# Encoder block on 8 cores: the first stage's steps placed by a table of times, token squares as TensorE products, casts shared by two engines

## The edit

Each step of the first stage gets a time in turns (`TURN1`), and every engine's list is sorted by these times. The sum of squares of a token comes from TensorE: the token columns as weights and as moving operand (`G`), of which VectorE takes the diagonal (`diag`). So the squares of the tokens on ScalarE and their products with ones go. VectorE casts the first half of a block, ScalarE the second. The squares of the latents go from GpSimd to ScalarE. The query latents' product is a step of its own (`cq`). All products but `G` share three PSUM areas of two banks; `G` has two single banks. There are four input buffers for three, and the first two loads stand ahead of the weights' load. Queries come 0.8 turns apart. The stage after also waits for the last query.

```diff
-    xs1 = [sb("xs%d" % i, [128, 4, TB], F32) for i in range(3)]
+    xs1 = [sb("xs%d" % i, [128, 4, TB], F32) for i in range(4)]
-    sqx = [sb("sqx%d" % i, [128, 4, TB], BF16) for i in range(2)]
+    dg1 = sb("dg", [128, 4, 128], F32)
-    P1_ITERATIONS = 19
-    q_at = {2: [0], 3: [1], 4: [2], 5: [3, 4], 6: [5, 6], 7: [7, 8], 8: [9, 10], 9: [11], ...
+    TURN1 = {'cast': -1.1, 'G': -0.25, 'diag': 0.0, 'c': 0.05, 'rstd': 0.2, 'craw': 0.3, 'sqq': 0.3, 'q': 0.35, 'qsum': 0.4, 'cq': 0.45, 'qroot': 0.45, 'sqc': 0.5, 'cqraw': 0.6, 'qscale': 0.6, 'krope': 0.7, 'sums': 0.85, 'cqsq': 0.9, 'roots': 1.0, 'qrope': 1.25, 'tq': 1.4, 'ckt': 1.5, 'cqT': 1.5, 'qt': 1.55, 'tr': 1.55, 'cqf': 1.55, 'ckvn': 1.7, 'krs': 1.7, 'ks': 1.85, 'ksq': 1.95, 'ksum': 2.05, 'kadd': 3.05, 'rkl': 3.25, 'rkT': 3.45, 'rk': 3.45}
+    def when1(kind, i):
+        if kind in ("x", "cast"):
+            return i // 2 + TURN1["cast"]
+        if kind in ("ks", "ksq", "ksum"):
+            return i // 2 + 0.45 * (i % 2) + TURN1[kind]
+        if kind in ("q", "sqq", "qsum", "qroot", "qscale", "qrope", "tq", "qt"):
+            return 0.8 * i + 3 + TURN1[kind]
+        if kind in ("kadd", "rkl", "rk", "rkT"):
+            return 4 * i + 3 + TURN1[kind]
+        return i + TURN1[kind]
...
+    order1 = steps1({"G": 16, "c": 16, "cq": NOB, "tr": 16, "cqT": NOB, "ks": 32, "q": 16, "tq": 16, "rk": 4})
+    ring1 = {e: r for r, e in enumerate(e for e in order1 if e[0] != "G")}
     def rp(*e):
-        return ps4[2 + ring1[e] % 2]
+        return ps4[ring1[e] % 3]
+    def gram1(b):
+        return bank(6 + b % 2)
...
+    def attention_may_start(engine):
+        engine.wait_ge("rkT", 3)
+        engine.wait_ge("qt", 15)
...
-            p.tensor_tensor(out=sqc[:], in0=craw[b % 2][:], in1=craw[b % 2][:], op=ALU.mult).then_inc(*C.inc("sqc", b))
...
+        columns(0)
+        columns(1)
         sp.e.dma_start(out=wcf[:].rearrange("p a b -> p (a b)"), in_=wcd).then_inc(*C.inc("w_c", "in", 16))
...
-                    m = mm_group(pe, sums1(t)[:, j:j + 1], [(sqx[k // 4][:, k % 4, j * 128:(j + 1) * 128], ones_bf[:, 0:1]) for k in range(8)])
+                    x = [xgb[t % 2][:, k, j * 128:(j + 1) * 128] for k in range(8)]
+                    m = mm_group(pe, gram1(t)[:, j * 128:(j + 1) * 128], [(xk, xk) for xk in x])
...
-            a.activation(out=sqx[n % 2][:], in_=xs1[n % 3][:], func=AF.Square).then_inc(*C.inc("sqx", n))
+            a.copy(out=xgb[b % 2][:, 4:8, :], in_=xs1[n % 4][:]).then_inc(*C.inc("xg1", n))
...
+        def latent_squares(b):
+            a.activation(out=sqc[:], in_=craw[b % 2][:], func=AF.Square).then_inc(*C.inc("sqc", b))
...
-            v.tensor_copy(out=xgb[(n // 2) % 2][:, 4 * (n % 2):4 * (n % 2) + 4, :], in_=xs1[n % 3][:]).then_inc(*C.inc("xg", n))
+            v.tensor_copy(out=xgb[b % 2][:, 0:4, :], in_=xs1[n % 4][:]).then_inc(*C.inc("xg0", n))
+        def token_sums(b):
+            dve.wait_ge("G1_ps", b)
+            v.tensor_tensor(out=dg1[:], in0=gram1(b).rearrange("p (j c) -> p j c", j=4), in1=identf[:].unsqueeze(1).broadcast_to([128, 4, 128]),
+                            op=ALU.mult).then_inc(*C.inc("ssx", (b, 0)))
+            dve.wait_ge("ssx", (b, 0))
+            v.tensor_reduce(out=rstd_tm[:, 4 * b:4 * b + 4], in_=dg1[:], op=ALU.add, axis=AXX).then_inc(*C.inc("ssx", (b, 1)))
```

More of the change, by code:

```diff
@@ L373, in build_nc @@
     ks1 = sb("ks1", [128, 4, 8, 16], F32)
-    rkT = [S2[:, i, :] for i in range(2)]
-    rsT = S2[0:16, 2, :]
+    rkT = [S2[:, i, :] for i in range(4)]
+    rsT = S2[0:16, 4, :]
     rs2 = sb("rs2", [128, 64], F32)
-    P1_ITERATIONS = 19
[L378 to L400, removed]
@@ new lines, in when1, with steps1 @@
+    def when1(kind, i):
[8 more added lines that the diff above has]
+        return i + TURN1[kind]
+    def steps1(counts, extra=()):
+        return [e for w, e in sorted([(when1(kind, i), (kind, i)) for kind, n in counts.items() for i in range(n)] + list(extra),
+                                     key=lambda z: (z[0], z[1][1]))]
@@ L479, in q_rope @@
             p.tensor_tensor(out=qn[:, :, 80:96], in0=qa1[:, :, 16:32], in1=qb1[:, :, 16:32], op=ALU.add).then_inc(*C.inc("qrope", t))
[L481 to L486, removed]
+        for kind, i in steps1({"krope": 16, "ckt": 16, "qrope": 16}):
+            {"krope": key_rope, "ckt": latents, "qrope": q_rope}[kind](i)
     def sp_p1(sp):
@@ L490, in columns @@
             b, k = n // 2, 4 * (n % 2)
[L491 to L495, removed]
+            if n >= 4:
+                sp.wait_ge("xg%d" % (n % 2), n - 4)
+            sp.e.dma_start(out=xs1[n % 4][:], in_=xT[k * 128:(k + 4) * 128, b * TB:(b + 1) * TB].rearrange("(k p) c -> p k c", p=128)).then_inc(
+                *C.inc(XSEM[n % 4], n, 16))
+        columns(0)
+        columns(1)
         sp.e.dma_start(out=wcf[:].rearrange("p a b -> p (a b)"), in_=wcd).then_inc(*C.inc("w_c", "in", 16))
-        for n in range(3):
+        for n in range(2, 4):
             columns(n)
         sp_setup_late(sp)
-        for n in range(3, 32):
+        for n in range(4, 32):
             columns(n)
-            if n in (19, 27):
-                store_rk(sp, n // 8 - 2)
-            if n == 22:
+            if n == 23:
+                store_rk(sp, 0)
+            if n == 25:
                 sp_norms(sp, 0)
                 sp_norms(sp, 1)
-        store_rk(sp, 2)
-        store_rk(sp, 3)
+        for g in range(1, 4):
+            store_rk(sp, g)
     def store_rk(sp, g):
         sp.wait_ge("rkT", g)
-        sp.e.dma_start(out=rkd[g * 128:(g + 1) * 128, :], in_=rkT[g % 2]).then_inc(*C.inc("rkd", g, 16))
+        if g:
+            sp.wait_ge("rkd", g - 1)
+        sp.e.dma_start(out=rkd[g * 128:(g + 1) * 128, :], in_=rkT[g]).then_inc(*C.inc("rkd", g, 16))
         if g == 0:
@@ L518, in free1 @@
         def free1(e):
-            if ring1[e] < 2:
+            if ring1[e] < 3:
                 return
-            kind, t = inring1[ring1[e] - 2]
+            kind, t = inring1[ring1[e] - 3]
             if kind == "tr":
@@ L526, in free1, with tokens, columns @@
             else:
-                pe.wait_ge(*{"cq": ("cqf", t), "ks": ("ksq", t), "q": ("qr", t), "tq": ("qt", t), "rk": ("rkT", t)}[kind])
+                pe.wait_ge(*{"c": ("craw", t), "cq": ("craw", ("q", t)), "cqT": ("cqf", t), "ks": ("ksq", t), "q": ("qr", t), "tq": ("qt", t),
+                             "rk": ("rkT", t)}[kind])
+        def tokens(b):
+            pe.wait_ge("xg0", 2 * b)
+            pe.wait_ge("xg1", 2 * b + 1)
+        def columns(b, out, n0, w):
+            tokens(b)
+            pe.wait_ge("setup", "wc")
+            for j in range(4):
+                at = (j // 2) * 512 + (j % 2) * w
+                m = mm_group(pe, out[:, at:at + w], [(xgb[b % 2][:, k, j * 128:(j + 1) * 128], wc[:, k, n0:n0 + w]) for k in range(8)])
+            return m
         pe.wait_ge("setup", "ident")
@@ L533, in pe_p1 @@
                 free1(e)
[L534 to L547, removed]
-                for j in range(4):
-                    m = mm_group(pe, sums1(t)[:, j:j + 1], [(sqx[k // 4][:, k % 4, j * 128:(j + 1) * 128], ones_bf[:, 0:1]) for k in range(8)])
-                m.then_inc(*C.inc("ss_ps", t))
+            if kind == "G":
+                tokens(t)
+                if t >= 2:
+                    pe.wait_ge("ssx", (t - 2, 1))
+                for j in range(4):
+                    x = [xgb[t % 2][:, k, j * 128:(j + 1) * 128] for k in range(8)]
+                    m = mm_group(pe, gram1(t)[:, j * 128:(j + 1) * 128], [(xk, xk) for xk in x])
+                m.then_inc(*C.inc("G1_ps", t))
+            elif kind == "c":
+                columns(t, rp(*e), 256, 160).then_inc(*C.inc("c_ps", t))
+            elif kind == "cq":
+                columns(t, rp(*e), 0, 256).then_inc(*C.inc("c_ps", ("q", t)))
             elif kind == "tr":
@@ L558, in pe_p1 @@
                 m.then_inc(*C.inc("tr_ps", t))
-            elif kind == "cq":
+            elif kind == "cqT":
                 pe.wait_ge("cqt", t)
@@ L602, in root, with cast @@
             return a.activation(out=x, in_=x, func=AF.Exp, scale=-0.5, bias=eps_t[:, bias:bias + 1])
[L604 to L607, removed]
-            a.activation(out=sqx[n % 2][:], in_=xs1[n % 3][:], func=AF.Square).then_inc(*C.inc("sqx", n))
+        def cast(n):
+            act.wait_ge(XSEM[n % 4], n)
+            b = n // 2
+            if b >= 2:
+                act.wait_ge("c_ps", b - 2)
+                act.wait_ge("G1_ps", b - 2)
+                if b - 2 < NOB:
+                    act.wait_ge("c_ps", ("q", b - 2))
+            a.copy(out=xgb[b % 2][:, 4:8, :], in_=xs1[n % 4][:]).then_inc(*C.inc("xg1", n))
         def rstd_block(b):
-            act.wait_ge("ss_ps", b)
+            act.wait_ge("ssx", (b, 1))
             s = slice(4 * b, 4 * b + 4)
-            a.activation(out=rstd_tm[:, s], in_=sums1(b), func=AF.Ln, scale=1.0 / D, bias=eps_t[:, 0:1]).then_inc(*C.inc("rstd_ln", b))
```

(175 more changed lines are left out.)

8 lines of the change are left out of this document (1 added, 7 removed).

## The program it belongs to

```python
h = rms_norm(x, g_mix)                      # x * rsqrt(mean(x*x) + eps) * g, 1024 wide
proj = h @ w_in
c_q, c_kv, k_rope, ... = split(proj)        # 256, 128 and 32 columns: the first stage
q = (rms_norm(c_q, g_q_a) @ w_q_b)          # 8 heads of 96
kv = (rms_norm(c_kv, g_kv_a) @ w_kv_b)      # 8 heads of 64 + 64
q = rms_norm(q, g_qn); k = rms_norm([k_nope, k_rope], g_kn)
# rope on the last 32 of q and k; then attention over 8192 keys, retention,
# gates, output projections, residual, and a SwiGLU feed-forward
```

## The kernel as it stood

| what | before |
|---|---|
| median of 3 timed runs | 2401.74 us (2399.6 to 2588.42) |
| the profiled execution, its own time | 2392.24 us |
| span of its slowest core (core 3) | 2390.7 us |
| whole span, busy: PE, DVE, ACT, POOL | 89%, 40%, 60%, 30% |
| 100 to 280 us, busy us: PE, DVE, ACT, POOL | 95.90, 109.71, 119.08, 110.44 of 180 |
| 100 to 280 us, granted TensorE clock, DMA share | 0.72, 0.41 |
| 0 to 35 us, busy us: PE, DVE, ACT, POOL | 9.48, 16.19, 10.27, 0.87 |
| 280 to 318 us, busy us: PE, DVE, ACT, POOL | 18.91, 21.60, 17.80, 15.11 |
| 318 to 340 us, DMA share | 0.94 |
| first product of attention (L1054) starts | 318.4 us |
| longest piece of the chain of waits up to 345 us | DMA rkb<-rkd, 12.74 us from 323.1 us |

### Its profile

How to read it: one execution, slowest core, us unless ns; L and a number is a source line. 1 busy time by engine, 2 the same in 40 slices (tenths; PEclk the granted TensorE clock), 3 DMA queues, 4 the chain that set the end, 5 groups by cost and what they waited for, 6 DMA issues and landing times.

```text
span 2390.7 us, 48219 instructions; the slowest of 8 cores (2371.7 to 2390.7 us)
## 1 busy us (share of the span) xinstructions
PE 2137.1 (89%) x18074; PEld 1144.3 (48%) x18074; DVE 944.8 (40%) x1385; ACT 1422.5 (60%) x1677; POOL 710.6 (30%) x817
## 2 busy tenths in 40 slices
PE   3655669999999999999999898887999799999999
PEld 1333425556555555556555444444444344444444
DVE  5556654234232423143303445663333431322313
ACT  4666648999999999999999634553112321011010
POOL 1456633630045301454100155674000001101110
PEclk8667779999999999999999999998999999999999
DMA  6334354443345535353722700004211524522436
GB/s 176 106 107 138 113 107 93 64 67 63 54 75 69 90 38 98 38 107 32 130 28 81 154 6 19 1 16 76 47 32 18 119 41 40 49 27 29 47 38 161
DMA packets 230849, 166.94 MB, mean 70 GB/s; under 512 B 174160, under 2 KB 189024, under 8 KB 229856
## 3 DMA queue, kind: packets, MB, share of 16 engines
q0 software_dynamic: 185168, 64.50, 24.8%
q1 hardware_dynamic: 45456, 99.36, 13.5%
HBM read 219.14 MB, written 8.66 MB: 95 GB/s over the span
## 4 chain that ended last, share of the span: by engine, by line
PE 71%; DVE 7%; ACT 6%; POOL 6%; issue 5%; DMA 4%; SPq 0%; DVEq 0%; ACTq 0%; POOLq 0%
PE psum L82 31%; PE psum L1054 19%; PE psum L1067 9%; PE psum L1027 3%; PE psum L1035 3%; ACT pt L1078 2%; DMA xs<-xT 2%; PE psum L1012 2%; POOL gS L1326 1%; ACT sqx L608 1%; DMA yT<-f 1%; POOL rr L1372 1%; POOL OBt L1377 1%; DMA rkb<-rkd 1%; POOL Qr L1333 1%
## 5 line engine op out<-in xcount | busy, mean ns | idle before, releaser
L1078 ACT ACTIVATE pt<-psum 128x1024 bf16<-128x1024 f32 x1024 | 987.4, 1021 | 48.1 <-PE psum L1054 30.4
L1067 PEld LDWEIGHTS psum<-Vp,pt 128*128 128x128 bf16 x8192 | 383.8, 97 | 243.4 <-issue 5.8
L1067 PE MATMUL psum<-Vp,pt 128*128 128x65 bf16 x8192 | 416.7, 193 | 1.0 <-ACT pt L1078 0.7
L1054 PE MATMUL psum<-QTodd,Kh 96*128 96x512 bf16 x1024 | 304.2, 378 | 10.0 <-ACT pt L1078 6.7
L1054 PE MATMUL psum<-OA,Kh 96*128 96x512 bf16 x1024 | 309.3, 383 | 2.3 <-DVE Kh L1098 1.3
L1894 ACT ACTIVATE f<-psum 128x512 f32<-128x512 f32 x88 | 52.5, 597 | 350.9 <-PE psum L82 350.9
L82 PE MATMUL psum<-x1n,wgu 128*128 128x512 bf16 x960 | 209.6, 380 | 0.0
L1098 DVE SCALAR_TENSOR_TENSOR Kh<-psum,gg,rkb 64x512 bf16<-64x512 f32 x128 | 95.1, 743 | 184.9 <-PE psum L1012 184.1
L1907 DVE TENSOR_TENSOR actT<-psum,f 128x512 bf16<-128x512 f32 x88 | 60.9, 692 | 237.9 <-PE psum L82 237.9
L82 PE MATMUL psum<-actT,wdn 128*128 128x512 bf16 x704 | 152.4, 379 | 0.0
L82 PEld LDWEIGHTS psum<-x1n,wgu 128*128 128x128 bf16 x960 | 94.2, 98 | 114.0 <-issue 1.6
(11 more groups left out here) (250 smaller groups left out, 2971.8 us busy)
## 6 DMA issues: line engine op xcount, KB each, us to landing
xs<-xT SPq DMA_DIRECT2D x32, 1024.0 KB, 7.3
rkb<-rkd SPq DMA_DIRECT2D x64, 512.0 KB, 4.0
xs<-xT SPq DMA_DIRECT2D x64, 256.0 KB, 2.9
xk<-xT POOLq DMA_DIRECT2D x48, 256.0 KB, 4.8
xw<-xR POOLq DMA_DIRECT2D x48, 256.0 KB, 5.2
yT<-f SPq DMA_DIRECT2D x32, 256.0 KB, 3.3
wgu<-wgu POOLq DMA_DIRECT2D x30, 256.0 KB, 5.6
wvp<-wvall POOLq DMA_DIRECT2D x10, 512.0 KB, 9.2
```

Of the source, the lines that this page charges most:

```text
L1054: m = pe.e.matmul(bank(n % 2 * 2 + i), lhsT=Kh2[h % 2][:, kt * 128:(kt + 1) * 128], rhs=QT(h)[0:96, qb * TB:(qb + 1) * TB], start=True, st ...
L1067: m = pe.e.matmul(outputs3(u)[:, j * 128:j * 128 + 65], lhsT=pt4[n % 4][:, i * 512 + j * 128:i * 512 + (j + 1) * 128], rhs=Vp[:, kt, h % 2 ...
L1078: a.activation(out=pt4[n % 4][:], in_=ps4[n % 2], func=AF.Exp).then_inc(*C.inc("exp", n))
```

## On the chip

Change in run time: -2.5%.

| what | before | after |
|---|---|---|
| ratio of the times (95% interval) | 1 | 0.9751 (0.9716 to 0.9786) |
| the profiled execution, its own time | 2392.24 us | 2341.4 us |
| span of its slowest core | 2390.7 us | 2339.6 us |
| second half of the rstd, first and last block | 35.1 and 299.5 us | 34.9 and 237.5 us |
| first score product of attention starts | 318.4 us | 260.0 us |

The median of its four runs is 2366.74 us (2337.18 to 2431.97), because two of the four ran with one die at a lower granted clock; the ratio leaves these out.

The account below looks back on a forecast made before the run. The prediction took the first stage to be bound by its lists' order, not by an engine. Blocks of 13.5 us for 17.6 save 61 us and a longer tail returns 8: 2401.7 - 61 + 8 = about 2349 us, range 2322 to 2388.

Parts of the forecast that it names:

- The sum: Whole kernel: 2401.7 less 61 us from shorter first-stage blocks, plus 8 for the tail, about 2349 us; nothing after changes.
- longer tail: End of the first stage: last key norms come 3.25 turns after the last rstd, giving back some 8 us.
- bound by the order of its lists, not by an engine: First stage: blocks take 17.6 us while no engine is busy for more than 119 of 180 us.
- The even block: First stage: sixteen rstd steps from 35.1 to 299.5 us, taken as 17.6 us for each block.
- The waits as evidence: First stage: TensorE waits 66.6 of 180 us behind the query's scaling; three areas and spread steps should take most away.
- The floor: First stage: busy times of 10.4 us ACT, 10.8 DVE and about 12 PE allow some 11 to 12 us a block.
- imperfect order: First stage: allowance above the floor of 11 to 12 us, putting the block at 13.5 us against 17.6.
- The strongest rival: First stage: fixed times fit badly, the block stays at 18.5 us, about 2423 us with the tail; no separate chance given.
- The cast on ScalarE: First stage: ScalarE takes one cast a block, at most 1.9 us, and loses two squares of 1.9 us.

## Afterwards

### Why the prediction was right in its time, and where its reasons were not

**The time.** Forecast were 2349 us in a range of 2322 to 2388 and a chance of 0.56 for faster by over 2%. Measured was 0.9751 (0.9716 to 0.9786) of the kernel before, 2340.9 us.

**The sum.** It took a block of 13.5 us for 17.6, which makes 61.5 us (61 in the sum), and gave back 8 for a longer tail. The blocks measured 13.51 us and 61.8 us less; from the last rstd to attention's first product it was 22.5 us for 18.9, 3.6 given back, less than half of the 8; attention starts 58.4 us earlier. The start was taken as even, and the first rstd came at 34.9 for 35.1 us. Nothing was to change after the stage: the profiled span is 51.1 us shorter, 7.3 less than the 58.4. But the profiled execution of the kernel before (2392.24 us) was itself faster than all four of its timed runs (2395.98 us and more), so the pair does not show a loss there.

**The main cause.** The first stage got shorter because three changes act together: lists sorted by a time for each step, with the queries spaced evenly; the new division of the work, above all the tokens' squares off ScalarE; and a third shared PSUM area. None was shown to carry the gain without the others. (Old work means both casts on VectorE, the tokens' squares on ScalarE and the latents' squares on GpSimd.) With three areas but the old lists and the old work the kernel took 1.0015 of the time before; with the new lists and the old work 0.9902; with the new work in the old lists 0.9925; with both 0.9751. With lists and work new but only two areas it took 0.9958, so 50 of the 60 us need the third area. In the work, the tokens' squares weigh most: with them put back on ScalarE, in place of the products on TensorE, the kernel took 0.9872, which costs 29 us. ScalarE was then busy for 87% of the steady stretch, with 13.6 us a block for 11.2. The granted clock fell from 0.88 to 0.69 in the same run, so a part of these 29 us may be TensorE's; that rival stays open. With the latents' squares alone put back on GpSimd it took 0.9779, which the intervals do not tell from 0.9751. That both changes together are worth more than their sum (2.6 points of per cent against 1.1 and 0.9) is at the edge of what the intervals can tell.

**The step that failed: "bound by the order of its lists, not by an engine".** It read the busy times (at most 119 of 180 us) as proof that the work did not count, and the lighter ScalarE entered the sum only as a lower floor. The runs showed the work to be worth about as much as the order: with the third area, 18 us in the old lists, and about 36 us on top of the new lists (0.9902 against 0.9751). ScalarE at 66% was still late for single steps, since its list makes it do two squares of 1.9 us a block ahead of others: with three areas, old lists and old work TensorE waited 50.4 of 180 us for these squares. And with the new lists and the squares back on it, ScalarE was busy for 87%.

**The even block.** The 17.6 us were taken for every block alike. Measured from the second rstd step of one block to that of the next, the kernel before took 19.4 us a block from block 5 to 9, where its lists have two queries an iteration, and 13.9 from block 9 to 15, where they have one. With the new lists, which have 1.25 queries a block throughout, and the old work it was 13.5 and 13.6. The prediction did not name this.

**The waits as evidence.** TensorE's 66.6 us of waits behind the query's scaling were read as what can be won. The waits did go, to 8.3 us in the 110 us from 127 to 237. But with three areas alone they went too (11.4 us in 180), and nothing was won, as TensorE's wait had moved to ScalarE's squares. The wait named the chain's latest step, not its price.

**The floor and the imperfect order.** The floor was put at 11 to 12 us a block, by TensorE's 12 at the low clock, and 13.5 allowed for imperfect order. The steady blocks, from block 5 on, measured 11.2 us. Of the 35 us by which the fifteen steps exceed fifteen times 11.2, 20 lie between the second rstd steps of blocks 3 and 4, which are 31.5 us apart. Set-up stands ahead of other work there three times: VectorE's for the decays ahead of scaling block 3's latents (which started 4.4 us after their rstd was done), VectorE's last angles ahead of block 4's diagonal (5.7 us of work), and ScalarE's last angles and decays ahead of block 4's rstd, whose sums were ready 7.9 us sooner. Another 10 us lie between blocks 1 and 2, which are 20.8 us apart. TensorE was not the bound: it was busy for 8.7 us a block (85.32 us in 110), for the 12 forecast, while the clock rose to 0.88 from 0.72. ScalarE came to 8.7 us a block for 10.4 forecast and VectorE to 9.8 for 10.8. VectorE was the busiest, at 87%; what held a block at 11.2 us was not tested. So the 13.5 was in part luck: the steady blocks were faster than that, and a few early steps, which the prediction did not name, were slower. What the block would give back with that set-up put elsewhere was not tried.

The Trainium skill, TensorE: Matmul & The Clock Gate, section "What's actually happening", says that the chip gates TensorE's clock between 1.2 and 2.4 GHz by how busy it has been. The trace agrees in part: TensorE busy for 53% of a stretch had 0.72 of full speed, for 78% it had 0.88. But the busy share alone does not give the clock. With two shared areas TensorE was busy for 67% at 0.83, and with the tokens' squares back on ScalarE for 67% at 0.69. The column products of the changed kernel took a mean of 248 ns for 339 before, in part because fewer of them are wide.

**The strongest rival** was that the fixed times fit badly and a block stays at 18.5 us, 2423 us in all. Two of the fifteen steps were longer than that, 20.8 and 31.5 us; the mean was 13.5.

**The cast on ScalarE** was put at 1.9 us at most and measured 1.893. By the Trainium skill, ScalarE: Activation LUTs, section "What ACT_TABLE_LOAD costs", an activation with immediate scale and bias takes 186 ns and 0.833 ns an element. That makes an estimate of 1892 ns for 2,048 from that page's figures, and the trace agrees.

### What to carry to other kernels

Here every engine was busy for 53 to 66% of a long stretch of the stage, and lists, buffers and the division of work held it back together. In such a stage test them crosswise before giving one of them the gain: here the longest wait only moved when the buffers were changed without the rest. And look at the single steps beside their mean: in the kernel before a block took 19.4 us where two queries fell into it and 13.9 where one did, and in the changed kernel the one with a burst of set-up work took 31.5 us beside 11.2 for the steady ones.

### What the runs showed of the hardware

- A switch of ScalarE's tables and back for one call of sine took 1.28 us each time, and the call began 0.02 us after the load. The Trainium skill, ScalarE: Activation LUTs, section "What ACT_TABLE_LOAD costs", puts 1.28 us on the load and a further 1.38 us on a drain. The load agrees. The load behind the sine began 0.01 us after it and the next activation 0.02 us after the load, so no drain shows there and this switch cost 1.3 us. Ahead of the first load ScalarE stood idle for 1.70 us, which the profile puts down to the angles from VectorE.
- One and the same GpSimd product (the latents' squares, 128x640) took a mean of 1995 ns in the kernel before and 1252 ns with only these squares put back on GpSimd in the changed kernel. No run shows why.
- The granted clock moved within the steady stretch of the changed kernel: 0.99 from 140 to 160 us, with TensorE busy for 14.09 of 20 us, and 0.75 from 160 to 180 us, with 16.26 of 20.
- Attention's first transfers of the key norms (`rkb`, 512 KB) are slow, and they are so at whatever time the stage ends. The chain of waits of the changed kernel between 255 and 310 us has two of them (start, length, what):

```profile
264.98 15.22 DMA rkb<-rkd
...
294.59 10.34 DMA rkb<-rkd
```

  The same view of the kernel before, between 315 and 420 us:

```profile
323.13 12.74 DMA rkb<-rkd
350.27 10.47 DMA rkb<-rkd
```

  The pair has moved with the stage's end, by 58.1 and 55.7 us, and has grown by 2.4 us. So most of the earlier start of attention is kept: attention starts 58.4 us sooner, the profiled span is 51.1 us shorter, and the ratio of the times says 60.
